# Block 0's LayerNorm by statistics products, and four more projection tiles behind its out projection

### Which function is being tuned?

```python
x = layer_norm(x, ln_in_g, ln_in_b)
proj = x @ w_in                      # 1024 -> 9 * 256 columns
xa, ga, xb, gb, gc, q, k, v, xp = jnp.split(proj, 9, axis=-1)
...                                  # RG-LRU (ya), gated convolution (yb), pooling (yd)
yc = stick_breaking(qh, k_all, v_all, p0, sb_bias)
mix = jnp.concatenate([ya, yb, yc, yd], axis=-1) @ w_out
x = layer_norm(ALPHA * x + mix, ln1_g, ln1_b)
x = layer_norm(ALPHA * x + jnp.square(jax.nn.relu(x @ w_ff1)) @ w_ff2, ln2_g, ln2_b)
```

### What was edited?

Block 0's LayerNorm takes the statistics products that blocks 1 to 4 have, so its transposes and the code around them are gone. Six tiles of the last block (K, Q and V) instead of two run behind block 0's out projection. The order of the last input-projection steps is changed, the queries' second and the weights' buffers lie where an input of block 0 lay, and the units of attention start at FIN_AT + 6, the last two in one half of the last step.

```diff
+LATES = [(g, c) for g in (K, Q, V) for c in (0, 1)]
+LATE = len(LATES)
-PRE = KT + 2
+PRE = KT + LATE
-STAT_AT = {base_of(b) + r: (b + 1, which) for b in range(NB - 1) for which, r in enumerate((65, 67))}
+def norm1_from(b):
+    return base_of(b - 1) + 64 if b else KT
+NORM1_AT = {norm1_from(b) + d: (b, d) for b in range(NB) for d in range(1 - KT, 6)}
...
-P_STEPS += [(p, b) for p in range(GRP, FIN) for b in range(NB)]
-P_STEPS += [(p, b) for b in range(NB) for p in range(FIN, NC_IN) if b < NB - 1 or p < NC_IN - 2]
+P_STEPS += [(p, b) for p in range(GRP, FIN - 2) for b in range(NB)]
+P_STEPS += [(p, b) for p in range(FIN - 2, FIN) for b in range(NB - 1)]
+P_STEPS += [(p, b) for b in (1, 0, 2, 3) for p in range(FIN, NC_IN)]
-FIN_AT = P_AT[FIN, 0]
+FIN_AT = P_AT[FIN, 1]
-    (g, c) for g in (K, Q, V) for c in (0, 1)]
+    (K, 0), (K, 1), (Q, 0), (V, 0), (Q, 1), (V, 1)]
-SPLIT = {16: 4, ..., 64: 14, 66: 15, 67: 16, 69: 17, 84: 18, 86: 19}
+SPLIT = {16: 4, ..., 63: 14, 65: 15, 66: 16, 67: 17, 82: 18, 83: 19}
 def p_taus(j, half):
-    tau = 2 * (j - 78) + 1 + half
-    return [tau] if 0 <= tau < ALONE else []
-V_AT_STEP = {78: 0, 81: 1, 83: 2}
+    tau = 2 * (j - FIN_AT - 7) + 1 + half
+    last = [ALONE - 1] if (j, half) == (N_P - 1, 1) else []
+    return [tau] + last if 0 <= tau else []
+V_AT_STEP = {FIN_AT + 7: 0, FIN_AT + 10: 1, FIN_AT + 12: 2}
...
-                if j == FIN_AT + 7:
+                if j == FIN_AT + 6:
                     load_q(1)
                     load_k(1)
...
-                    if n == KT and g == 2:
-                        pe.wait_ge(s_oev, KT)
-                        second_half(xr, 0)
-                    if n == KT + 1 and g == 4:
-                        norm1_back(range(4))
-                    if n in STAT_AT and g == 2:
-                        norm1_stat(*STAT_AT[n])
+                    for which, at in ((0, (1, 0)), (1, (2, 2))):
+                        if n in NORM1_AT and (NORM1_AT[n][1], g) == at:
+                            norm1_stat(NORM1_AT[n][0], which)
...
-                if n == KT - 3:
+                if n == KT:
                     attention_paused(ALONE)
-                    pe.wait_ge(s_oev, 4)
-                    first_half(xr)
-                if n == PRE:
-                    norm1_back(range(4, KT))
...
             def round_q(w):
                 act.wait_ge(s_qin, 32 * (w + 1))
+                if w == 1:
+                    act.wait_ge(s_pst, P_AT[NC_IN - 1, 0] + 1)
...
             def round_w(t):
                 act.wait_ge(s_tr, t + 1)
+                if t == 0:
+                    act.wait_ge(s_pst, P_AT[NC_IN - 1, 0] + 1)
...
             def attention(tau):
+                if tau == 2:
+                    sigmoids(tau)
                 if 2 <= tau < N_UNITS + 2:
                     round_w(tau - 2)
-                if tau < N_UNITS:
+                if tau != 2 and tau < N_UNITS:
                     sigmoids(tau)
...
-                if j == FIN_AT + 7:
+                if j == FIN_AT + 6:
                     round_q(0)
                     round_k(0)
```

More of the change, by code:

```diff
@@ L136, in tile_at @@
     if kind == "late":
-        return AT[V, i]
+        return AT[LATES[i]]
     if kind == "up":
@@ L365, in build @@
             with ExitStack() as e4:
+                wth = sb_at("wT_hi", [P, 4, CHW], F32R, X_AT, e4)
+                wtl = sb("wT_lo", [P, 4, CHW], F32R, e4)
+                vhl = sb("v_hi_lo", [P, 4, P], F32R, e4)
+                qs1 = sb("q_hi_lo_1", [P, CHW], F32R, e4)
+                sb("behind_q_hi_lo_1", [P, CHW], F32, e4)
                 khl = sb("k_hi_lo", [P, 2, 2, CHW], F32R, e4)
                 vmk = sb("v_made", [P, 2, 4, P], F32R, e4)
-                vhl = sb("v_hi_lo", [P, 4, P], F32R, e4)
-                qs = sb("q_hi_lo", [P, 2, CHW], F32R, e4)
+                qs0 = sb("q_hi_lo_0", [P, CHW], F32R, e4)
+                sP = sb("s_prompt", [P, 3, CHW], F32, e4)
                 nP = sb("n_prompt", [P, 5, CHW + 1], F32, e4)
-                sP = sb("s_prompt", [P, 3, CHW], F32, e4)
-                wth = sb_at("wT_hi", [P, 4, CHW], F32R, X_AT, e4)
-                wtl = sb("wT_lo", [P, 4, CHW], F32R, e4)
             with ExitStack() as e4:
@@ L420, in w_lo, with q_of @@
             return whl[n % 3 - 1] if n % 3 else wc, 1
+        def q_of(w):
+            return qs1 if w % 2 else qs0
         def halves(w):
@@ L487, in build @@
         s_row, s_out, s_so = sem("row_scaled"), sem("y_stored"), sem("state_stored")
-        s_fh, s_fc, s_natd = sem("first_half_transposed"), sem("first_half_copied"), sem("first_half_normalised")
+        s_fh, s_fc = sem("first_half_transposed"), sem("first_half_copied")
         s_row2 = sem("last_half_rows_scaled")
@@ L491, in build @@
         s_hstep, s_hev = sem("token_half_done"), sem("token_half_summed")
-        s_lev, s_late = sem("late_evacuated"), sem("late_stored")
+        s_lev, s_late = sem("late_evacuated"), [sem(f"late_stored{n}") for n in range(2)]
         s_sum, s_spr, s_del, s_sq = sem("ln_sum_made"), sem("ln_spread_made"), sem("ln_deviation_made"), sem("ln_deviation_squared")
@@ L509, in place_free, with late_stored @@
                 eng.wait_ge(other, (b - 1) * KT + k + 1)
+        def late_stored(eng, done):
+            for u in range(2):
+                eng.wait_ge(s_late[u], 16 * len(range(u, done, 2)))
         def wait_apart(eng, sem, value):
@@ L650, in load_q @@
                 stored(Q, h // 2, c)
+                if c == CH - 1:
+                    late_stored(sp, LATE)
                 rows = proj_d[AT[Q, h // 2], HD * (h % 2):HD * (h % 2) + HD, c * CHW:(c + 1) * CHW]
@@ L660, in load_k @@
                 stored(K, h // 2, a)
+                if a == CH - 1:
+                    late_stored(sp, LATE)
                 rows = kv_out[h // 2, HD * (h % 2):HD * (h % 2) + HD, a * CHW:(a + 1) * CHW]
@@ L673, in load_v_rows @@
                 if a == CH - 1:
-                    sp.wait_ge(s_late, 32)
+                    late_stored(sp, LATE)
                 rows = vmk[:, 0, :, :].rearrange("p j c -> p (j c)").bitcast(F32)
@@ L722, in load_y @@
                 if b == 1:
-                    sp.wait_ge(s_bt, NB * KT + KT)
+                    sp.wait_ge(s_lny, KT)
                 if b > 1:
@@ L797, in _ @@
                             sample_pages(u)
-                if n - KT in (2, 3):
+                if 0 <= n - KT - 2 < LATE:
                     i = n - KT - 2
+                    g, c = LATES[i]
+                    dst = proj_d[AT[g, c]] if g == Q else kv_out[2 * (g == V) + c]
                     sp.wait_ge(s_lev, i + 1)
-                    sp.dma_start(kv_out[2 + i, :, (NB - 1) * BLK:], stage[:, i, :]).then_inc(s_late, 16)
+                    sp.dma_start(dst[:, (NB - 1) * BLK:], stage[:, i % 2, :]).then_inc(s_late[i % 2], 16)
                 if n + 4 < N_STEPS:
@@ L905, in scores @@
                 c, h, a = SETS[v]
-                q = qs[:, (c * NH + h) % 2, i * P:(i + 1) * P]
-                pe.matmul(PS[:, 6, 0:w], q, khl[:, v % 2, 0, 0:w], start=True, stop=False)
-                pe.matmul(PS[:, 6, 0:w], q, khl[:, v % 2, 1, 0:w], start=False, stop=True).then_inc(s_z, 1)
+                q = q_of(c * NH + h)[:, i * P:(i + 1) * P]
+                pe.matmul(PS[:, 6, 0:w], q, khl[:, 1 - v % 2, 0, 0:w], start=True, stop=False)
+                pe.matmul(PS[:, 6, 0:w], q, khl[:, 1 - v % 2, 1, 0:w], start=False, stop=True).then_inc(s_z, 1)
             def turn(t):
@@ L1132, in last_tiles @@
                             pe.wait_ge(s_hev, 3)
-                            second_half(acc, NR, (0, 1))
+                            second_half(acc, (0, 1))
                         w_h, w_l = w_at(w_hi(n), k), w_at(w_lo(n), k)
@@ L1152, in first_half, with second_half @@
                     ins.then_inc(s_fh, 1)
-            def second_half(src, done, js=range(NR)):
+            def second_half(src, js):
                 for j in js:
-                    pe.wait_ge(s_fc, done + j + 1)
+                    pe.wait_ge(s_fc, j + 1)
                     for k in range(4):
@@ L1160, in second_half @@
                     ins.then_inc(s_ft, 1)
[L1162 to L1173, removed]
             def norm1_stat(b, which):
-                pe.wait_ge(s_llo, 2 * (b - 1) + which + 1)
+                pe.wait_ge(s_llo, 2 * b + which + 1)
                 if which == 0 and b == NB - 1:
@@ L1234, in _ @@
             pe.wait_ge(s_hev, 6)
-            second_half(acc, NR, (2, 3))
+            second_half(acc, (2, 3))
         @block.scalar
@@ L1249, in split_hi @@
                 act.activation(halves(wp_hi(p)), raw_halves(p), ACT.Copy).then_inc(s_wh, 1)
-            def norm(src, dst, j, col):
-                act.activation(dst, src, ACT.Identity, bias=nmr[0:ROW, col:col + 1], scale=rstd[0:ROW, col:col + 1]).then_inc(s_nat, 1)
             def block_std(b):
@@ L1340, in round_q @@
                 act.wait_ge(s_qin, 32 * (w + 1))
+                if w == 1:
```

(162 more changed lines are left out.)

21 lines of the change are left out of this document (1 added, 20 removed).

### What did one profiled run look like?

How to read it: one execution, slowest core, us unless ns; L and a number is a source line. 1 busy time by engine, 2 the same in 40 slices (tenths; PEclk the granted TensorE clock), 3 DMA queues, 4 the chain that set the end, 5 groups by cost and what they waited for, 6 DMA issues and landing times.

```text
span 2454.9 us, 36687 instructions
## 1 busy us (share of the span) xinstructions
PE 2409.3 (98%) x13263; PEld 2329.0 (95%) x13263; DVE 1584.8 (65%) x2230; ACT 1289.6 (53%) x1981; POOL 237.6 (10%) x525
## 2 busy tenths in 40 slices
PE   6999999999999999999999999999999999999998
PEld 6999999999999999999999999999999999999997
DVE  7545662656777787777778777757655665863335
ACT  5466522545656745556555565554445555344432
POOL 0012320200101100111100011000122130000000
PEclk9999999999999999999999999999999999999999
DMA  8434454533444434444443443333565674343332
GB/s 249 147 110 147 156 177 134 166 123 126 160 127 157 131 115 140 133 149 140 126 131 119 130 146 117 130 119 115 168 191 186 203 236 141 116 136 120 112 117 83
DMA packets 141219, 351.64 MB, mean 143 GB/s; under 512 B 20318, under 2 KB 63839, under 8 KB 140911
## 3 DMA queue, kind: packets, MB, share of 16 engines
q1 hardware_dynamic: 128686, 312.88, 40.0%
q0 software_dynamic: 12352, 36.42, 4.6%
HBM read 300.11 MB, written 49.12 MB: 142 GB/s over the span
## 4 chain that ended last, share of the span: by engine, by line
PE 91%; DVE 4%; ACT 3%; issue 1%; DMA 1%; SPq 0%; DVEq 0%; ACTq 0%
PE PS L1111 21%; PE PS L1113 21%; PE PS L1112 21%; PE PS L866 5%; PE PS L864 5%; PE PS L865 5%; PE PS L917 2%; PE PS L939 1%; PE PS L938 1%; PE PS L907 1%; PE PS L1001 1%; PE PS L908 1%; PE PS L1031 1%; PE PS L989 1%; PE PS L887 1%
## 5 line engine op out<-in xcount | busy, mean ns | idle before, releaser
L1411 ACT ACTIVATE w_hi_lo<-w_raw 128x1024 fp32r<-128x1024 f32 x240 | 252.7, 1053 | 283.4 <-PE PS L1113 279.6
L1111 PE MATMUL PS<-a_hi,w_hi_lo 128*128 128x416 f32 x1080 | 385.0, 357 | 1.9 <-DVE a_lo L2163 1.9
L1113 PE MATMUL PS<-a_hi,w_hi_lo 128*128 128x416 f32 x1080 | 378.9, 351 | 0.0
L1112 PE MATMUL PS<-a_lo,w_hi_lo 128*128 128x416 f32 x1080 | 378.1, 350 | 0.0
L1964 DVE TENSOR_TENSOR w_hi_lo<-w_raw,w_hi_lo 128x1024 fp32r<-128x1024 f32 x240 | 292.5, 1219 | 57.2 <-ACT w_hi_lo L1411 54.6
L1111 PE MATMUL PS<-h_hi,w_hi_lo 128*128 128x416 f32 x824 | 294.5, 357 | 0.0
L1113 PE MATMUL PS<-h_hi,w_hi_lo 128*128 128x416 f32 x824 | 289.9, 352 | 0.0
L1112 PE MATMUL PS<-h_lo,w_hi_lo 128*128 128x416 f32 x824 | 289.1, 351 | 0.0
L1991 DVE TENSOR_TENSOR h_lo<-h_full,h_hi 128x416 fp32r<-128x416 f32 x160 | 94.6, 591 | 224.3 <-ACT h_hi L1426 224.1
L1111 PEld LDWEIGHTS PS<-a_hi,w_hi_lo 128*128 128x128 f32 x1080 | 202.8, 188 | 5.4 <-DVE a_lo L2163 2.8
L1112 PEld LDWEIGHTS PS<-a_lo,w_hi_lo 128*128 128x128 f32 x1080 | 203.3, 188 | 2.1
(11 more groups left out here) (327 smaller groups left out, 5196.2 us busy)
## 6 DMA issues: line engine op xcount, KB each, us to landing
w_raw<-w_all SPq DMA_DIRECT2D x380, 512.0 KB, 3.5
proj_scratch<-stage SPq DMA_DIRECT2D x70, 208.0 KB, 1.9
k_rows<-kv_out SPq DMA_DIRECT2D x80, 128.0 KB, 4.0
v_hi_lo<-v_scratch SPq DMA_DIRECT2D x40, 256.0 KB, 4.3
x_scratch<-x_full SPq DMA_DIRECT2D x20, 416.0 KB, 2.9
x_residual<-x_scratch SPq DMA_DIRECT2D x5, 1664.0 KB, 7.8
pages<-ck SPq DMA_DIRECT2D x64, 128.0 KB, 2.1
pages<-ck POOLq DMA_DIRECT2D x64, 128.0 KB, 2.5
```

The costliest lines, as they stand in the source:

```text
L1111: pe.matmul(out, w_h, mh_[:, k, :], start=(g == 0), stop=False)
L1112: pe.matmul(out, w_h, ml_[:, k, :], start=False, stop=False)
L1113: ins = pe.matmul(out, w_l, mh_[:, k, :], start=False, stop=(g == KT - 1))
L1411: act.activation(halves(w_hi(n)), raw_halves(n), ACT.Copy).then_inc(s_wh, 1)
```

### How fast was the old version?

| what | value |
|---|---|
| time, median of 3 runs | 2457.78 us (2457.37 to 2458.42) |
| profiled execution | 2456.47 us, span 2454.9 us |
| TensorE busy | 2409.3 us, 98% |
| VectorE busy | 1584.8 us, 65% |
| ScalarE busy | 1289.6 us, 53% |
| chain that ended last | TensorE 91%, VectorE 4%, ScalarE 3% |

### What was expected?

TensorE, busy for 98% of the span, was taken as the bound. A 9.0 us LayerNorm gain less 4.0 us at the start of attention and 2.5 us at the projections' end left 2.5 us: 2455.3 us, range 2449.5 to 2460.

### What happened to the run time?

About level: a run takes 0.5% more time than it did.

The changed kernel takes 2470.26 us (median of 5 runs, 2466.58 to 2472.46), against 2457.68 us before (5 runs, 2454.86 to 2458.42). The ratio is 1.005, 95% interval 1.0038 to 1.0061: it is slower by 0.5%. The profiled execution took 2466.58 us with a span of 2465.0 us, 10.1 us more than the 2454.9 us of before.

The account below looks back on a forecast made before the run.

Parts of the forecast that it names:

- The LayerNorm's gain: Block 0's LayerNorm: transposes and idle time go, 10.0 us; four statistics products cost about 1.0 us; net gain 9.0 us.
- 2.6 us of waits around the transposes: Block 0's LayerNorm: 0.7 us idle before the last transpose group and 1.9 us before the first up step, counted as saved.
- The start of attention: First units of attention: a late-row wait, less a sigmoid wait mostly gone, plus delayed fourth scores; 4.0 us lost.
- the 2.05 us wait of the second scores: Start of attention: TensorE's wait for a sigmoid held back until the seventh step, 2.05 us, mostly goes.
- ScalarE's hold until a step's end: Start of attention: ScalarE holds the second query set until a step ends, delaying the fourth scores by about 1.5 us.
- the new wait: First key and query rows: use moves one step sooner, loads stay, so TensorE newly waits about 4.5 us.
- The end of the projections: Last projection step: two attention units share it, a weight split and block 0's residual load come late; 2.5 us lost.
- The way to the other side: Out projection: residual load and late splits stop it for 9 us rather than 2.5, giving 2462 us; no separate chance given.

### Why was the prediction wrong?

The forecast was 2455.3 us with a range of 2449.5 to 2460.0, and 2470.26 us was measured. The main cause: two loads came too late, and TensorE, which was busy for 98% of the time, stood still for them. The first key and query rows were used a step sooner but not loaded sooner, and TensorE waited 6.6 us for them. The attention rows of block 0's out projection were issued right behind the residual's load, which had gone out 17.7 us ahead of them before, and TensorE waited 3.9 us for those. Its granted clock fell to half behind each wait. With the query and key rows loaded sooner alone the kernel took 2462.96 us, with the attention rows loaded sooner alone 2463.17 us, with both 2456.12 us, the time of the kernel before (2456.65 us beside it; ratio 0.9983 to 1.0002). So the two loads are worth what the change had cost, 12.6 us.

**The LayerNorm's gain, put at 9.0 us: right in kind, a little too large.** The transposes went (1.9 + 1.9 + 3.6 us of busy time) and four products of 0.35 us came. With the attention rows in time, the stretch from the out projection to the first down product was 7.4 us shorter than before, step for step. The sum had counted 2.6 us of waits around the transposes as wholly saved; 0.8 us in front of the first up step stayed, and a wait for an input tile of the out projection grew from 0.6 to 1.1 us.

**The start of attention, put at 4.0 us lost: the step that failed.** The reasons were right: the row loads stayed at their step and their use came a step sooner; the 2.05 us wait of the second scores went; ScalarE's hold until a step's end delayed the fourth scores, by 2.2 us where 1.5 was forecast. But the new wait was put at 4.5 us, from the 7.0 us between evacuation and last low part in the kernel before, as though the queue stayed the same. The change also moved the load of the value rows ahead of the query and key rows in SyncE's queue, and that load waited for a store issued 1.9 us earlier. From evacuation to low part it then took 8.8 us, and the wait was 6.6 us: the 0.3 us of before, a step of 4.5 us and 1.8 us of longer path. Further waits of 0.6 to 1.4 us came in the last units of attention, where two of them share the last step (the next term had a part of these). The whole stretch from the first scores to the out projection lost 14.0 us where the sum had 4.0: 9.5 us more idle time, and 7.6 us of work at half clock, which cost 3.8 us.

**The end of the projections, put at 2.5 us: mis-sized.** The residual's load did stand ahead of the attention rows, as said, and those were used 7.9 us after their issue, against 3.2 us in the kernel before. The wait was 3.9 us and 1.7 us of clock came on top: 5.6 us from this load alone, where the whole term had 2.5. With the attention rows issued first they were used after 3.5 us, and the stretch from the out projection to the first down product became 5.5 us shorter. The way to the other side that the prediction named (a stop of the out projection, 2462 us) was thus the right kind of mechanism at one of the two places.

**The clock, not in the sum at all.** The prediction priced a wait by its length. In the profile of the changed kernel TensorE worked 11.0 us at 1.2 GHz behind its waits, which cost 5.5 us; in the kernel before it worked at 2.4 GHz through the whole stretch. When the first wait was filled with 32 products whose results nobody reads, the low stretch behind it was gone. The Trainium skill, on the page "TensorE: Matmul & The Clock Gate", Part 1, says that the array's clock is set by how busy the engine has been recently and has these two levels. The trace agrees, with 0.50 behind 6.6 us of standing still and 1.00 when that time was filled. The clock fits with the median having moved by 12.6 us where the profile moved by 10.1: the mean granted clock of the five runs of the changed kernel is 0.992 to 0.995, the profiled one being the 0.995, where the runs of the kernel before lie at 0.995 to 0.998.

What stays open: the last units of attention, with the same waits of 0.6, 1.1, 0.3 and 1.4 us in the changed kernel and the four made from it, ran at half clock for about 6.8 us in the profiles of those four, and at full clock in the changed kernel's. That profile is of its fastest run; the other four have a mean clock of 0.992 or 0.993, so they may have had this stretch too, but no trace shows it. It costs about 2.7 us, an estimate from the 5.5 us that TensorE worked in it with both loads sooner. Even with both loads in time, then, the LayerNorm's 7.4 us are used up by 8.8 us lost among the units of attention, half of it in waits; how to win these back was not tried.

### What carries over to other kernels?

Where a change starts a consumer sooner, follow its inputs back through the queue that brings them: the loads have to move with it, and what stands ahead of them in the same queue (a store awaited, a large transfer not yet needed) counts too: here 1.8 us for the first keys and 4.4 us for the attention rows. When the bounding engine is busy for 98%, a saving of 7.4 us of its work is lost to one late load (6.6 us of wait and 2.1 us of slow work behind it), so list every load whose distance to its use the change shortens before adding up what it removes. Price a wait of TensorE above its length when it is some microseconds long: here the work right behind the two long waits ran at half clock for 4.2 and 3.4 us.

### What did the runs show of the hardware?

The granted clock fell while TensorE stood still (at 401.0 us, in the wait from 397.0 to 403.7 us of the changed kernel) and stayed low for the first 4.2 us of work behind it. It also fell in stretches where TensorE only had several short waits: in the kernel with the first wait filled, from 468.7 to 475.6 us, among waits of 0.6, 1.1, 0.3 and 1.4 us. The same waits brought such a stretch in the other three experiments' profiles too, and left the clock at 1.00 in the profile of the changed kernel. Whether such a stretch comes is thus not told by the waits alone. In the queue, attention rows issued behind a weight load and the residual were used after 7.9 us, and after 3.5 us when they were issued ahead of both. One kernel's runs spread by 6 us (2466.58 to 2472.46 us), with the mean clock falling from 0.995 to 0.992 from the fastest to the slowest.
